# Six plain column pairs ahead of the seven-product pairs in a conv-FFN, with the hand-over reordered

**Profile.** One profiled execution on the slowest core, in us unless ns is written; L12 is line 12 of the kernel. 1 busy time (PEld: TensorE's weight loads), 2 busy tenths in 40 slices (PEclk: granted clock), 3 DMA queues, 4 the chain that ended last, 5 costly groups with the idle time before them and its releaser, 6 DMA issues. The chain is left out here.

```text
span 1269.7 us, 25047 instructions
## 1 busy us (share of the span) xinstructions
PE 1210.7 (95%) x9927; PEld 1148.7 (90%) x9927; DVE 801.9 (63%) x1263; ACT 687.6 (54%) x1255; POOL 616.7 (49%) x365
## 2 busy tenths in 40 slices
PE   5899999988999988999999999999997999999998
PEld 5889999988999988999989898889986999997886
DVE  8898222899999986111455555554699999986002
ACT  7997443445666664222556665633255666664223
POOL 5433566453444435565655455319663444435431
PEclk9899999997999999999999999999997999999999
DMA  8333333233333323333221211112332344313231
GB/s 174 64 75 70 113 95 91 68 83 89 112 100 101 100 63 91 88 89 112 69 77 54 64 51 51 51 35 84 100 84 67 103 114 115 104 67 101 99 110 73
DMA packets 179541, 109.47 MB, mean 86 GB/s; under 512 B 7100, under 2 KB 173789, under 8 KB 179165
## 3 DMA queue, kind: packets, MB, share of 16 engines
q1 hardware_dynamic: 179141, 107.83, 30.7%
q10 hardware_dynamic: 288, 0.07, 0.0%
HBM read 101.59 MB, written 2.10 MB: 82 GB/s over the span
## 5 line engine op out<-in xcount | busy, mean ns | idle before, releaser
L386 POOL TENSOR_TENSOR wL<-raw,wH 128x1024 fp32r<-128x1024 f32 (+1 forms) x114 | 278.3, 2444 | 346.1 <-ACT wH L382 320.3
L1073 PE MATMUL ps<-FB,wH 128*128 128x264 f32 (+1 forms) x1904 | 354.7, 287 | 20.7 <-ACT snap L1741 11.3
L1073 PEld LDWEIGHTS ps<-FB,wH 128*128 128x128 f32 x1904 | 303.2, 194 | 22.5 <-ACT snap L1741 11.7
L1073 PE MATMUL ps<-FB,wL 128*128 128x264 f32 (+1 forms) x952 | 274.4, 288 | 0.0
L382 ACT ACTIVATE wH<-raw 128x1024 fp32r<-128x1024 f32 (+1 forms) x114 | 119.1, 1046 | 234.6 <-PE ps L1164 87.1
L1073 PEld LDWEIGHTS ps<-FB,wL 128*128 128x128 f32 x952 | 183.2, 192 | 0.0
L2780 POOL TENSOR_TENSOR wL<-raw,wH 128x1024 fp32r<-128x1024 f32 x34 | 82.7, 2432 | 117.7 <-ACT wH L1697 117.7
L2780 POOL TENSOR_TENSOR wL<-Wsum,wH 128x1024 fp32r<-128x1024 f32 x34 | 82.4, 2424 | 77.9 <-ACT wH L1697 77.9
L2419 DVE SCALAR_TENSOR_TENSOR ps<-u,PV,ps 128x528 f32<-128x528 f32 (+1 forms) x136 | 103.1, 758 | 2.9 <-ACT ps L1779 1.8
L1278 PE MATMUL ps<-hgH,wH 128*128 128x264 f32 x384 | 83.2, 298 | 0.0
L1278 PE MATMUL ps<-hgH,wL 128*128 128x264 f32 x384 | 78.2, 285 | 0.0
(11 more groups left out here) (353 smaller groups left out, 3050.4 us busy)
## 6 DMA issues: line engine op xcount, KB each, us to landing
raw<-ffn_w_up SPq DMA_DIRECT2D x88, 512.0 KB, 4.5
raw<-ffn_w_down SPq DMA_DIRECT2D x38, 512.0 KB, 3.4
raw<-attn_w_qkv SPq DMA_DIRECT2D x24, 512.0 KB, 3.7
raw<-s_w_glu SPq DMA_DIRECT2D x16, 512.0 KB, 4.1
TT<-KD SPq DMA_DIRECT2D x64, 64.0 KB, 2.4
raw<-attn_w_o SPq DMA_DIRECT2D x8, 512.0 KB, 3.9
raw<-ffn_w_down SPq DMA_DIRECT2D x8, 384.0 KB, 3.4
xb<-x SPq DMA_DIRECT2D x8, 256.0 KB
```

Source lines behind the costliest of these rows:

```text
L386: nc.gpsimd.tensor_tensor(wL[:, slot, 0:nk], raw[:, slot % 2, 0:nk], wH[:, slot, 0:nk].bitcast(F32), ALU.subtract).then_inc(w_lo, 1)
L1073: mm = nc.tensor.matmul(ps[:, bank, 0:width], w[:, at, k, :], x[:, k], start=first and k == 0 and i == 0, stop=k == 3 and i == 2, skip_gro ...
```

**Starting point.**

- median of 3 runs: 1266.1 us
- profiled execution: 1271.5 us, span 1269.7 us, mean granted TensorE clock 0.983
- busy, share of the span: PE 95%, DVE 63%, ACT 54%, POOL 49%
- hand-over from plain to fast pairs: about 276 to 312 us (layer 0), 940 to 980 us (layer 1)
- PE waits in the second hand-over: 6.2 us for ACT snap L1741, 2.8 us for DVE wL L2386, 2.2 us for DVE u L2289

**Task.**

```python
def conv_ffn(h, w_up, conv_w, conv_b, w_down):        # w_up: 1024 x 5632, w_down: 2816 x 1024
    L = h.shape[1]
    up = h @ w_up
    up_p = jnp.pad(up, ((0, 0), (CONV_WIDTH - 1, 0), (0, 0)))
    c = conv_b + sum(conv_w[j] * up_p[:, j:j + L] for j in range(CONV_WIDTH))   # width 3
    gate, val = jnp.split(c, 2, axis=-1)
    return (jax.nn.silu(gate) * val) @ w_down

for i in range(DEPTH):                                # DEPTH = 2
    h = h + mixer_i(rms_norm(h, norm_mix_gain[i]))    # 0: S5 state space, 1: differential attention
    h = h + conv_ffn(rms_norm(h, norm_ffn_gain[i]), ...)
out = rms_norm(h, final_norm_gain)[:, N_META:]
```

**Patch.** PLAIN goes from 5 to 6, so FAST from 17 to 16, and banks of PSUM are renumbered to suit. On ScalarE two more weight tiles are rounded, and the rounding of the first fast pair's weights and its first snapshot come ahead of the silu of a plain pair. On VectorE the third factor's low part comes ahead of the first weight sums, and the sums and low parts of the first pairs are reordered. On GpSimd the low parts of the factors B22 and T4 come ahead of the first fast pair's weights. The diff is shown whole.

```diff
--- before.py
+++ after.py
@@ -51,7 +51,7 @@
 PV_COLS = 401
 
 
-PLAIN = 5
+PLAIN = 6
 FAST = FT - PLAIN
 
 
@@ -83,7 +83,7 @@
     pool = {(n, s): 2 * s + i for s in range(FAST) for i, n in enumerate(("AA", "S23"))}
     order = []
     for s in range(FAST):
-        order += [("S1", s)] + ([("S4", s - 1)] if s else []) + [("A22", s)]
+        order += ([("S4", s - 1)] if s else []) + [("S1", s), ("A22", s)]
     return pool, {p: i for i, p in enumerate(order + [("S4", FAST - 1)])}
 
 
@@ -92,7 +92,7 @@
 STEPS = 2 * PLAIN + 3 * FAST
 SIDE = 4 * ((PLAIN + 1) % 2)
 X_BANK, W_BANK, S1_BANK = 6 - SIDE, SIDE + 2, SIDE + 3
-TOKEN_BANK = (0, 6, 4, 2)
+TOKEN_BANK = (0, 2, 4, 6)
 
 
 def pair_count(l, s):
@@ -1835,21 +1835,31 @@
                 split_hi(act, nu + 9, (nu + 9) % 4, (nu + 9) // 2)
                 plain_taps(2)
                 plain_silu(1)
+                for j in range(10, 12):
+                    split_hi(act, nu + j, (nu + j) % 4, (nu + j) // 2)
+                plain_taps(3)
+                plain_silu(2)
                 direct_top(0)
                 sums_23(0)
-                plain_taps(3)
-                plain_silu(2)
+                sum_1(0)
+                plain_taps(4)
+                direct_last(0)
+                first_snap(0)
+                plain_silu(3)
                 for s in range(FAST):
                     more = s + 1 < FAST
-                    sum_1(s)
+                    if s:
+                        sum_1(s)
                     if s >= 2:
                         silu(s - 2)
-                    direct_last(s)
+                    if s:
+                        direct_last(s)
                     if s >= 2:
                         val_in(s - 2)
-                    first_snap(s)
-                    if s == 0:
-                        plain_silu(3)
+                    if s:
+                        first_snap(s)
+                    if s == 1:
+                        plain_silu(4)
                     if more:
                         direct_top(s + 1)
                     else:
@@ -1862,13 +1872,12 @@
                     second_snap(s)
                     sum_4(s)
                     if s == 1:
-                        plain_silu(4)
+                        plain_silu(5)
                     if s:
                         gate_in(s - 1)
                     else:
-                        plain_taps(4)
-                    if s == 0:
                         third_snap(0)
+                        plain_taps(5)
                     if more:
                         sums_23(s + 1)
                     else:
@@ -2466,30 +2475,36 @@
                 factor_low(F_T2)
                 after(n)
                 n = plain_taps(1, 0)
-                first_sums()
+                factor_low(F_T3)
                 after(n)
                 multiply(1)
                 drain(3)
-                factor_low(F_T3)
                 n = plain_taps(2, 1)
                 factor_low(F_T1)
                 after(n)
                 n = plain_taps(2, 0)
+                first_sums()
+                after(n)
+                multiply(2)
+                drain(4)
+                n = plain_taps(3, 1)
+                weight_low("S1", 0)
+                after(n)
+                n = plain_taps(3, 0)
                 sum_4(0)
                 after(n)
-                n = plain_taps(3, 1)
+                n = plain_taps(4, 1)
                 after(n)
-                last = plain_taps(3, 0)
-                multiply(2)
-                weight_low("S1", 0)
-                drain(4)
+                last = plain_taps(4, 0)
+                multiply(3)
+                drain(5)
                 for s in range(FAST):
                     more = s + 1 < FAST
                     if s:
                         bottom_right(s - 1)
                     if s:
+                        weight_low("S4", s - 1)
                         weight_low("S1", s)
-                        weight_low("S4", s - 1)
                     weight_low("A22", s)
                     if more:
                         sum_1(s + 1)
@@ -2497,19 +2512,18 @@
                         after(last)
                         top_left(0)
                     elif s == 1:
-                        n = plain_taps(4, 1)
+                        multiply(4)
+                        n = plain_taps(5, 1)
                         after(n)
-                        last = plain_taps(4, 0)
+                        last = plain_taps(5, 0)
                     else:
                         last = val_tap_0(s - 2, val_tap_1(s - 2))
                     if more:
                         sum_2(s + 1)
-                    if s == 0:
-                        multiply(3)
-                    elif s == 1:
+                    if s == 1:
                         after(last)
-                        multiply(4)
-                    else:
+                        multiply(5)
+                    elif s:
                         bank_multiply(s - 2, last)
                     if more:
                         sum_3(s + 1)
@@ -2787,12 +2801,13 @@
                     V.tensor_tensor(FB[:, low_at(f), :, 0:width], FBf[:, low_at(f), :, 0:width],
                                     FB[:, high_at(f), :, 0:width].bitcast(F32), ALU.subtract).then_inc(fb_lo_pool, 1)
 
-                for j in range(4, 2 * PLAIN):
+                for j in range(4, 2 * PLAIN - 1):
                     split_lo(pool, nu + j, (nu + j) % 4)
+                factor_low(F_B22, 11)
+                split_lo(pool, nu + 2 * PLAIN - 1, (nu + 2 * PLAIN - 1) % 4)
+                factor_low(F_T4, 12)
                 weight_low("AA", 0)
-                factor_low(F_B22, 11)
                 weight_low("S23", 0)
-                factor_low(F_T4, 12)
                 weight_low("AA", 1)
                 weight_low("S23", 1)
                 for s in range(2, FAST):
```

**After the run.** The kernel needs nearly the same time, 0.40% more.

The changed kernel takes 1270.63 us (median of 6 runs, 1269.34 to 1272.84) against 1265.84 us of the kernel before in the same runs: 1.0040 times, 95% interval 1.0029 to 1.0050. It is slower by 4.8 us where 8 us of gain were forecast.

What follows compares the result with a forecast made beforehand. TensorE bounds each channel mixer except at the hand-over, set by VectorE's queue. There 7 us later against 10.0 us saved gains 3 us, plus about 1 us of clock, per layer; two layers 8 us: 1258 us, between 1247 and 1266.

Steps and rivals of the forecast that it cites:

- The first two steps: At the hand-over, VectorE's queue sets the pace, and the second fast pair's low part ends 7 us later.
- The step that failed: Behind the second fast pair's low part, 84 fewer matmuls save 10.0 us against 7 us later: 3 us gained per layer.
- the 5.1 us for the first snapshot: At the hand-over, TensorE's wait for the first snapshot should nearly go, since snapshot and rounding now precede the silu.
- VectorE's added work: Before the second fast pair: a drain 1.31 us, four taps 3.0 us, two GpSimd stalls about 2.2 us each; 7 to 8.5 us.
- VectorE has no idle time there: In the hand-over from plain to seven-product pairs, VectorE is never idle, so its queue sets the hand-over.
- The strongest way to the other side: GpSimd's extra parts and sixth drain delay the second fast pair 11 us, clock falls as before: 1269 us; slower overall 0.13.
- 1 us more from a less reduced clock: At the hand-over, a less reduced TensorE clock adds about 1 us per layer to the 3 us gained.
- the 12 added matmuls: Per layer, 96 plain matmuls added before the hand-over and 84 removed behind it: 12 more, 1.4 us.

**Why the prediction was wrong.**

The change made the kernel slower, 1.0040 times (1.0029 to 1.0050), where 1258 us and a gain of 8 us were forecast. There are two causes. The gain at the hand-over from plain to fast pairs did not come, which is some 10 of the 12.6 us between forecast and result; and a load behind the fast pairs became late, which is the other 3 us and the larger part of the slowdown itself.

**Main cause of the slowdown: a load that became late, in a place that the diff does not touch.** Six plain pairs leave 16 fast pairs in place of 17. Fast pairs alternate between two weight buffers, and the first down-projection weights go into the odd pairs' buffer. With an even number of fast pairs that buffer is held by the last pair, so these loads start at 455.65 us in place of 445.74 us in layer 0. ScalarE, whose order has the rounding of these weights ahead of a snapshot of the last fast pair, is held, and TensorE waits 2.1 us at the start of the down-projection of layer 0, where a second trace of the kernel before shows a wait of 0.2 us; this down-projection starts 1.9 us later. The five-pair kernel with only this late load took 1272.67 us, 1.0048 times. The six-pair kernel with only the first two loads moved to the other buffer took 1267.82 us, 1.0015 times: about three fifths of the slowdown are gone (0.40% to 0.15%). The forecast put this term at nothing: it did not look behind the hand-over at all. A line that holds `FAST % 2` was in the kernel, and the number that it depends on was in the diff.

**Why the gain did not come: the waits moved along VectorE's queue.** The forecast said that VectorE's queue sets the hand-over, that the low part of the second fast pair, where it let the hand-over end, would come 7 us later, and that 10.0 us of products saved behind it would leave 3 us per layer. The first two steps were about right. TensorE's last wait before was for the low part of the weight sum S4 of the first fast pair; that part ended at 305.86 us in place of 299.61 us, 6.3 us later, and the product that needs it started 6.4 us later, without a wait. (The low parts of the second pair's own weights came 8.8 and 6.3 us later.) The step that failed is the last one, that nothing waits behind that point. The taps of the sixth plain pair, its silu and the product stand in VectorE's order ahead of the sum that frees the first fast pair's bank for the third. TensorE waited 4.1 us for this sum, in each layer, where the second trace of the kernel before has waits of 0.2 and 0.6 us. The first product of the third pair started at 318.49 us in place of 309.99 us, 8.5 us later, and behind the wait the granted clock was low again (0.88 from 320 to 330 us, with 75 matmuls, in place of 1.00 and 85). Ahead of that point the 5.1 us for the first snapshot went, as forecast, but 4.0 us for the drain of the sixth plain pair came: the forecast had priced that drain as VectorE's time and not as a wait of TensorE. From the first plain matmul to the first snapshot of the third-last fast pair, layer 0 took 215.6 us before (second trace) and 215.5 us after, layer 1 217.3 and 218.4 us: together a loss of 1.0 us where a gain of 8 us was forecast. The kernel with the early loads still lost 1.9 us (0.15%; 0.8 to 3.0 us by its interval).

The forecast's own terms for VectorE's added work, 1.31 + 3.0 + 2 x 2.2 us, add up to 8.7 us and not to "7 to 8.5"; that changes little. Its "VectorE has no idle time there" is nearly so: VectorE was busy for 9.33 of the 10 us from 290 to 300 us.

**That it is VectorE's work and not the order.** With the late taps of plain pairs 3 to 5 shortened to 64 columns the six-pair kernel took 1257.92 us, 12.7 us less. That this time is the forecast one is chance, for the kernel leaves out work. Order alone did nothing: with five pairs and the first snapshot ahead of the silu, the 5.1 us wait for the snapshot turned into waits for VectorE's low parts (7.9 us, and 0.6 us without a name, 8.3 us before) and the time was 1.0000 times that of before. With six pairs and the third snapshot of the second fast pair 3.1 us sooner, the 4.1 us wait stayed, and the time was 1.0043 times.

**The strongest way to the other side was not the one that came.** The forecast feared that the second fast pair would wait 11 us longer. Its low parts came 8.8 and 6.3 us later. The time of that way, 1269 us, is near the measured one, for another reason.

**The "1 us more from a less reduced clock"** per layer came in layer 0 and not in layer 1. From 282 to 330 us in layer 0 the granted clock was 0.86 on average before and 0.93 after, and TensorE did 300 matmuls in 39.4 busy us in place of 290 in 40.1. At 0.119 us for each of the 10 matmuls this is about 1.8 us (an estimate from these rows); it paid for the 12 added matmuls, 1.4 us. In layer 1 the granted clock was 0.90 from 930 to 1000 us in both.

What stays open: how much of the 6 us of the late load alone is the waits (2.1 us in each layer) and how much the granted clock that fell behind them; no run kept the one without the other. Of these 6 us, 2.2 us are lost by the start of the down-projection of layer 0, where the wait of 2.1 us (0.2 us before) is nearly all of them, and 3.6 us from the last plain to the last fast product of layer 1, where the wait of 2.1 us (0.3 us before) is about half. Whether six plain pairs would beat five if both had less work on VectorE was not run either.

**What to carry to other kernels.**

When the longest wait is one engine's backlog, moving the waiting instruction in another engine's order moves the wait to the next product of that backlog; only less work on that engine ahead of the hand-over shortens it, and the sum must follow the queue past the first point at which it is caught up. A count that changes by one also changes its parity: look through the kernel, not the diff, for buffers, banks and loads that depend on it, and read the stage behind the one that is changed. Before the end of a stage is compared, set the profiled execution's time beside the median of the timed ones, and take a second trace where they differ: here 5 us of the first one belonged to that execution and not to the kernel.

**What the runs showed of the hardware.**

In the instructions shown here, a GpSimd instruction under way held VectorE where both of VectorE's inputs lay in SBUF, and not where one lay in PSUM. A tap with all operands in SBUF, issued at 279.13 us while GpSimd was at work, took 2.97 us in place of 0.76 us. GpSimd's and VectorE's timelines of the kernel before:

```profile
278.06 3.48 POOL L2787 TENSOR_TENSOR FB<-FBf,FB 128x1056 fp32r<-128x1056 f32 x1
289.78 2.44 POOL L2780 TENSOR_TENSOR wL<-raw,wH 128x1024 fp32r<-128x1024 f32 x1 [8.24 <-ACT wH L1697]
296.70 2.36 POOL L2780 TENSOR_TENSOR wL<-Wsum,wH 128x1024 fp32r<-128x1024 f32 x1 [4.48 <-ACT wH L1697]
```

```profile
297.14 0.69 DVE L2386 TENSOR_TENSOR wL<-ps,wH 128x512 fp32r<-128x512 f32 x1 [0.67 <-ACT wH L1697]
297.75 1.86 DVE L2386 TENSOR_TENSOR wL<-Wsum,wH 128x512 fp32r<-128x512 f32 x1
```

The tap of 279.13 us ended at 282.10 us, 0.56 us after GpSimd's first instruction here (281.54 us). The drain at 289.89 us reads PSUM and one SBUF operand and ran beside the second of these, its two instructions together in 1.31 us. The Trainium skill, "SBUF — State Buffer", section "Terms", has VectorE and GpSimd share a port pair by an exclusive lock held for the full instruction; the trace agrees for the tap, and the drain was not held. Beside the third, one and the same subtraction was not held with an operand in PSUM (`ps`, 0.69 us) and was held with both in SBUF (`Wsum`, 1.86 us, to 0.55 us after GpSimd's end).

Which of the two engines is held can change from one execution to the next. Two traces of the kernel before have spans of 1269.7 and 1265.6 us. In both, late in layer 0, a VectorE subtraction with both operands in SBUF starts 0.05 to 0.06 us behind a GpSimd instruction. In the first it took 2.89 us, the next one beside GpSimd 2.31 us, and TensorE waited 3.0 us for the two. In the second both took 0.70 us, and GpSimd's instruction took 3.64 us in place of 2.39 us. In the first, TensorE's granted clock was 1.00 in the 8 us around these waits and 0.79 in the next 8 us; in the second it was 1.00 in both.
